# Large query tiles ahead of small ones within the groups of two attentions

**Trace summary.** One profiled execution on the slowest core, in us unless ns is written; L12 is line 12 of the kernel. 1 busy time (PEld: TensorE's weight loads), 2 busy tenths in 40 slices (PEclk: granted clock), 3 DMA queues, 4 the chain that ended last, 5 costly groups with the idle time before them and its releaser, 6 DMA issues.

```text
span 2415.6 us, 36441 instructions
## 1 busy us (share of the span) xinstructions
PE 2378.7 (98%) x12861; PEld 1960.8 (81%) x12861; DVE 893.8 (37%) x1820; ACT 1048.3 (43%) x1704; POOL 978.0 (40%) x504
## 2 busy tenths in 40 slices
PE   9999999999999999999999999999999999999998
PEld 7887888888778888888888877888887797888886
DVE  7975322211577733222125244221212674211212
ACT  7575444422346744343336343432322584432421
POOL 4822444444442234444443314444443414444441
PEclk9999999999999999999999999999999999999999
DMA  4311223233310023223332212222222202222221
GB/s 157 115 35 45 95 92 100 89 111 104 124 62 11 2 70 104 97 94 104 105 106 72 86 35 79 90 102 96 96 95 79 79 10 70 96 98 97 99 98 61
DMA packets 57878, 202.95 MB, mean 84 GB/s; under 512 B 7072, under 2 KB 7968, under 8 KB 57392
## 3 DMA queue, kind: packets, MB, share of 16 engines
q1 hardware_dynamic: 54864, 196.02, 24.3%
q10 hardware_dynamic: 2912, 5.55, 0.6%
HBM read 199.44 MB, written 2.10 MB: 83 GB/s over the span
## 4 chain that ended last, share of the span: by engine, by line
PE 72%; issue 15%; POOL 7%; DVE 3%; ACT 2%; DMA 0%; POOLq 0%; DVEq 0%; ACTq 0%
PE bank L815 59%; POOL w_lo L644 7%; PE bank L1049 2%; PE bank L1032 2%; PE bank L1023 2%; PE bank L1150 1%; PE bank L1125 1%; PE bank L1136 1%; ACT h_hi L1659 1%; PE bank L1539 1%; DMA w_raw<-in_weights 0%; PE bank L1520 0%; PE bank L959 0%; POOL score L748 0%; DVE tmp L2307 0%
## 5 line engine op out<-in xcount | busy, mean ns | idle before, releaser
L644 POOL TENSOR_TENSOR w_lo<-w_raw,w_hi 128x1024 fp32r<-128x1024 f32 x368 | 885.1, 2406 | 1219.3 <-ACT w_hi L1616 1209.5
L815 PE MATMUL bank<-h_hi,w_hi 128*128 128x512 f32 x1640 | 648.1, 395 | 4.8 <-DVE tmp L2710 1.4
L815 PE MATMUL bank<-h_hi,w_lo 128*128 128x512 f32 x1640 | 639.7, 390 | 0.0
L815 PE MATMUL bank<-h_lo,w_hi 128*128 128x512 f32 x1640 | 639.5, 390 | 0.0
L1616 ACT ACTIVATE w_hi<-w_raw 128x1024 fp32r<-128x1024 f32 x368 | 386.9, 1051 | 240.3 <-PE bank L815 214.4
L815 PEld LDWEIGHTS bank<-h_hi,w_hi 128*128 128x128 f32 x1640 | 308.6, 188 | 79.1 <-issue 6.9
L815 PEld LDWEIGHTS bank<-h_lo,w_hi 128*128 128x128 f32 x1640 | 308.8, 188 | 64.9 <-issue 2.2
L815 PEld LDWEIGHTS bank<-h_hi,w_lo 128*128 128x128 f32 x1640 | 308.5, 188 | 65.0
L815 PE MATMUL bank<-mact_hi,w_hi 128*128 128x512 f32 x512 | 199.3, 389 | 1.7 <-DVEq L2573 1.7
L815 PE MATMUL bank<-mact_hi,w_lo 128*128 128x512 f32 x512 | 199.2, 389 | 0.0
L815 PE MATMUL bank<-mact_lo,w_hi 128*128 128x512 f32 x512 | 199.2, 389 | 0.0
(11 more groups left out here) (426 smaller groups left out, 3403.3 us busy)
## 6 DMA issues: line engine op xcount, KB each, us to landing
w_raw<-in_weights SPq DMA_DIRECT2D x368, 512.0 KB, 3.3
out<-x ACTq DMA_DIRECT2D x8, 256.0 KB, 2.0
x<-in_xT SPq DMA_DIRECT2D x4, 256.0 KB, 7.1
x<-in_xT ACTq DMA_DIRECT2D x4, 256.0 KB, 7.3
memx<-in_memT SPq DMA_DIRECT2D x1, 1024.0 KB, 9.9
cmp_w1k<-in_cmp_w ACTq DMA_DIRECT2D x1, 1024.0 KB, 4.9
cmp_w1v<-in_cmp_w ACTq DMA_DIRECT2D x1, 1024.0 KB, 6.5
rope_c<-in_rope_c SPq DMA_DIRECT2D x1, 256.0 KB, 8.0
```

The costliest lines, as they stand in the source:

```text
L644: nc.gpsimd.tensor_tensor(w_lo[:, t % RING, :], w_raw[:, t % RAW, :], w_hi[:, t % RING, :].bitcast(F32), ALU.subtract).then_inc(lo_ready, 1)
L815: r = nc.tensor.matmul(out, a, b, start=first and n == 0, stop=last and n == 2)
```

**Old kernel.**

| | us |
|---|---|
| median time | 2417.26 |
| the profiled execution's own time | 2417.43 |
| its span | 2415.6 |
| TensorE busy in the span | 2378.7 (98%) |
| ScalarE busy in the span | 1048.3 (43%) |
| VectorE busy in the span | 893.8 (37%) |
| stretch 145 to 194 (first attention): TensorE, ScalarE, VectorE busy | 48.68, 40.72, 33.04 |
| stretch 735 to 831 (second attention): TensorE, ScalarE, VectorE busy | 94.83, 74.17, 71.73 |

**Task.**

```python
# first attention, for each head
s = einsum('bthd,btkd->bthk', qi, k_sel) * HEAD_DIM ** -0.5
p = masked_softmax(s, valid)
o = einsum('bthk,btkd->bthd', p, v_sel)
# second attention, for each head
o = gi[..., 0:1] * o_c + gi[..., 1:2] * o_s + gi[..., 2:3] * o_w
```

**Patch.** The order of the units within a group is changed; the groups and their contents stay. A unit keeps the place of its output in PSUM that it had before, by a new field.

```diff
-Unit = namedtuple("Unit", "n kind head qt branch columns")
+Unit = namedtuple("Unit", "n kind head qt branch columns place")
...
     if kind == "dsa":
-        return [[(head, qt, 1) for qt in range(TT)] for head in range(TOK_HEADS)]
+        return [[(head, qt, 1) for qt in (2, 3, 1, 0)] for head in range(TOK_HEADS)]
     if kind == "nsa":
-        return [[(head, qt, br) for qt in tiles for br in (1, 2)] for head in range(TOK_HEADS) for tiles in ((0, 3), (1, 2))]
+        return [[(head, qt, br) for qt in tiles for br in (1, 2)] for head in range(TOK_HEADS) for tiles in ((3, 0), (2, 1))]
...
-            units.append(Unit(n, kind, head, qt, branch, slice(start, end)))
+            units.append(Unit(n, kind, head, qt, branch, slice(start, end), sorted(places, key=lambda p: (p[1], p[0], p[2])).index(place)))
...
-                head, first, second = units[0].head, units[0].qt, units[2].qt
+                head, first, second = units[0].head, units[2].qt, units[0].qt
...
-                for place, unit in enumerate(units):
+                for unit in units:
...
-                            r = nc.tensor.matmul(group_sums(unit.n)[rows, place, :], weights[:, n * P + rows.start:n * P + rows.stop], v,
+                            r = nc.tensor.matmul(group_sums(unit.n)[rows, unit.place, :], weights[:, n * P + rows.start:n * P + rows.stop], v,
...
-                n, kind, head, qt, _, _ = units[0]
+                n, kind, head = units[0].n, units[0].kind, units[0].head
+                qt, last_qt = min(unit.qt for unit in units), max(unit.qt for unit in units)
...
-                    step_of = units[2].qt - qt
-                    gate = gates[:, qt:units[2].qt + 1:step_of, 3 * head + 1:3 * head + 3]
+                    gate = gates[:, qt:last_qt + 1:last_qt - qt, 3 * head + 1:3 * head + 3]
```

More of the change, by code:

```diff
@@ L177, in numbered @@
         units, start = [], 0
-        for head, qt, branch in places:
+        for place in places:
+            head, qt, branch = place
             end = start + P * len(key_tiles(kind, qt))
-            units.append(Unit(n, kind, head, qt, branch, slice(start, end)))
+            units.append(Unit(n, kind, head, qt, branch, slice(start, end), sorted(places, key=lambda p: (p[1], p[0], p[2])).index(place)))
             n, start = n + 1, end
```

**Forecast.** TensorE, busy nearly everywhere, was taken as the bound; waits for ScalarE's late moves, 5 us in the first attention and 13 us in the second, sum to 18 us reaching the end: 2435 us, range 2423 to 2444.

**After the run.** Change in run time: +0.67%.

The changed kernel took 2433.45 us (median of 6 runs, 2431.99 to 2434.0) against 2417.22 us before (median of 6, 2415.43 to 2419.38): a ratio of 1.0067, 95% interval 1.0056 to 1.0078, so 16.2 us slower. The spans of the two profiled executions, 2432.2 and 2415.6 us, differ by 16.6 us. Added lines move the numbers in the changed kernel by one: transposes are now at L1033, scores at L1024, values at L1050, maxima at L2363, exponentials at L1745, and ScalarE's moves, its copies of transposed weights out of PSUM, at L1753.

A forecast was written before the change was run, and what follows sets the result against it.

The forecast's parts named there:

- the term for the 384-led groups: Second attention, groups where 384-wide scores lead: TensorE was to lose about 0.35 us in each.
- 0.1 us early: First attention before the change: ScalarE's last two moves end at 164.41, the last tile's values are due at about 164.53.
- The rival forecast, 2411 us: Large tiles first cover late moves, ScalarE sheds columns to VectorE, issue gap goes: 6 us, ending at 2411; chance of faster 0.07.
- the 0.17 us issue gap ahead of the values: Rival's claim: the gap before the values goes in all 36 groups of both attentions, 6 us.

**Why the prediction was right.**

**The main cause.** The kernel became slower because ScalarE works its list in a fixed order, and the change put wide work ahead of what TensorE needs next. ScalarE copies the transposed weights of a group's last two tiles (the moves) only after the next group's first two exponentials. With large tiles first, those are 384 and 512 columns wide in the first attention, their maxima come later, and the copy starts 3.43 us into a group, just when TensorE has used up the two large tiles' values (3.44). TensorE waits about 0.4 us, and a group of the first attention lasts 4.36 us instead of 3.88. This was shown by changing ScalarE's order alone in the changed kernel, copies ahead of the second exponential: the group fell to 3.80 us and the kernel from 2433.45 to 2413.91 us, while the same reordering in the kernel before gave only 2.7 us.

**The first attention.** The forecast said that scores would start about 0.4 us later, the first maximum at 1.5 us, the exponentials end near 3.5 us, the copy be done at 3.9 us, and that a group would lose 0.5 us, 5 us in all. In the trace after, the first maximum starts 1.54 us into the group, the exponentials end at 3.54, the values go on at 3.86, a group loses 0.48 us, and the stretch from first to last value grew from 44.1 to 49.1 us. The path and its times were right. Two details were loose: the pair of exponentials was to take a little under 1.27 us and took 1.34, and twelve groups of 0.5 us make 6 us, not 5; 5.0 us were measured, with 11 groups that wait. With this attention's part of the change alone the kernel took 2420.31 us, 3.1 us more than before, and 4.4 to 5.1 us more among executions at the same clock.

**The second attention.** The forecast was 0.75 us in groups where 512-wide scores lead and 0.35 us in the others, 13 us in all. Measured: 4.64 against 3.93 us (0.71) and 4.04 against 3.89 us (0.15), and 10.2 us from first to last value. The mechanism holds; the term for the 384-led groups was mis-sized. The copies there are 128 wide, and the values before them are 32 of the forty, so the copies come only a little late: the forty values take 1.70 us, where they took 1.39 or 1.54 before. About 0.4 of the 10.2 us are not this wait but a low clock at the start: there the way from one group's first value to the next group's takes 4.60 us, and 4.21 us in later groups of the same kind.

**The sum.** 18 us were forecast to reach the end. Inside the two attentions 15.2 us were lost, and the time rose by 16.2 us. Of what is left between, a part stands in the trace ahead of the second attention: TensorE waits 2.5 us for the first exponentials there, where it waited 1.0 us before, and the way to the first values is 1.3 us longer (0.5 us where ScalarE's order was altered and the clock stayed up). That piece was not in the forecast and was not tried by itself. The clock has a part too: between executions of the same mean granted clock, 0.997, the medians are 2433.49 and 2418.18 us, 15.3 us apart. So 16.2 us so near to 18 is in small part chance: the second attention fell short by 3 us, and pieces that the forecast did not have made up for some of it.

**The copies "0.1 us early" before.** The forecast took this from the first attention of the kernel before, and there it holds: with the copies put earlier in that kernel, its first attention takes 44.0 us from first to last value, where it took 44.1. Elsewhere the copies did come late before. That run took 2414.53 us, 2.7 us less (interval 0.2 to 5.1), of which by its trace 0.7 us lie in the second attention and 0.9 us in each of the two memory attentions, on which the forecast said nothing.

**The way to a faster kernel.** The rival forecast, 2411 us, said that large tiles first would cover the late copies, relieve ScalarE, and remove the 0.17 us issue gap ahead of the values. ScalarE was relieved, by 9.4 us, and TensorE gained nothing: being less busy did not make ScalarE earlier at the one place that counted. The gap stayed: 7.2 us in 42 places after, 7.1 in 42 before. The extra cover showed only once the copies also stood earlier: a group of the first attention then lasts 3.80 us, against 3.88 with small tiles first. On the whole kernel that is not shown to pay: with the copies earlier it takes 2413.91 us with large tiles first and 2414.53 us with small ones, a difference within the spread of the runs, so most of the gain against 2417.22 us comes from the earlier copies alone.

**What to carry to other kernels.**

When several engines take turns on a pipeline of unequal tiles, an order is good or bad only together with the order of every other engine's list: look for the item that the limiting engine needs next, and count what stands ahead of it, and how wide that is. Relief in total busy time (here 9.4 us of ScalarE) says nothing about this. A chain summed from the rows of one group (start of scores, maximum, exponentials, copy) gave the first attention's loss per group: 0.5 us forecast, 0.48 measured. An experiment that removes a loss needs its twin on the kernel before: without it, the 0.6 us between the two tile orders would have been read as 3.3.

**What the runs showed of the hardware.**

TensorE's granted clock fell to 0.50, the lower of its two levels (1.2 of 2.4 GHz), for a few microseconds in single places, which are only in part the same from kernel to kernel. Windows of after (stretch, its length, busy us and instructions by engine PE, PEld, DVE, ACT, POOL, then PEclk, DMA share and GB/s):

```profile
747.00:749.00 2.00, 2.00 (x16) 1.67 (x15) 1.97 (x8) 1.43 (x5) 0.00 (x0) 0.50 0.00 0
```

This was behind the 2.5 us wait ahead of the second attention; the first forty values after it took 2.09 us, where the first forty before took 1.50. But the changed kernel with ScalarE's copies put earlier had the same wait, 2.54 us, and kept its clock; from the end of the wait to the first value it took 2.43 us, and the changed kernel 3.25. Windows of that run:

```profile
740.00:742.00 2.00, 2.00 (x47) 1.77 (x47) 1.72 (x8) 1.53 (x5) 0.00 (x0) 1.00 0.03 8
```

And the kernel before had such a stretch elsewhere, behind shorter waits, the last of 1.33 us. Windows of before:

```profile
1370.00:1372.00 2.00, 2.00 (x6) 1.52 (x6) 0.00 (x0) 0.00 (x0) 2.00 (x1) 0.50 0.00 0
```

So in these runs a wait of 2.5 us was followed by the low clock once and not another time. The stretch of the changed kernel cost about 1.2 us, an estimate from these rows (3.25 against 2.43 us, and 4.60 against 4.21 us in the group behind it), which is why the groups' own distances, and not the difference of two spans, carry the account above.
